# Low parts of weight quarters: a DMA that adds the weights to the negated rounded quarter, in place of a GpSimd subtraction

### What does this kernel compute?

```python
D_MODEL = 1024
D_FF = -(-(8 * D_MODEL) // (3 * 256)) * 256      # 2816

def swiglu_ffn(h, w_in, w_out):
    g, u = jnp.split(h @ w_in, [D_FF], axis=-1)
    return (jax.nn.silu(g) * u) @ w_out
...
    yp = yp + swiglu_ffn(rmsnorm(yp, norm_ffn[i]), w_ffn_in[i], w_ffn_out[i])
    ys = ys + swiglu_ffn(rmsnorm(ys, norm_ffn[i]), w_ffn_in[i], w_ffn_out[i])
```

### What was edited?

For the pairs that aren't the first of the seven-product scheme in their phase (all but 4, 8 and 16: 15 pairs in each layer, 90 quarters in all), ScalarE writes the negative of the rounded quarter into the low tile, and GpSimd then issues a DMA that reads the quarter's weights (256 KB) from HBM again and adds them to that tile. The other 18 quarters keep the subtraction. TensorE waits for the DMA's semaphore, and the staging slot is free once the negative is written, as the DMA doesn't read it.

```diff
+def by_transfer(f):
+    return f >= N_DIRECT and f not in (N_DIRECT, PHASES[1][0], PHASES[2][0])
+
+def negated(l, f):
+    return sum(by_transfer(g) for g in range(FC)) * l + sum(by_transfer(g) for g in range(f + 1))
...
+        def low_of(q, l, f):
+            if q[0] == "S":
+                return q_lo[q], ordinal(l, f)
+            return (q_moved[q], 16 * negated(l, f)) if by_transfer(f) else (q_lo[q], ordinal(l, f) - negated(l, f))
...
             def stage_free(n):
...
                 l, f = SEVEN[n]
+                q = "A12" if n == IN_AT[l][f] else "A22"
                 sp.wait_ge(summed["S3"], ordinal(l, f))
-                sp.wait_ge(q_lo["A12" if n == IN_AT[l][f] else "A22"], ordinal(l, f))
+                if by_transfer(f):
+                    sp.wait_ge(q_neg[q], negated(l, f))
+                else:
+                    sp.wait_ge(*low_of(q, l, f))
...
             def quarter_low(q, l, f):
...
-                pool.wait_ge(q_hi[q], ordinal(l, f))
-                nc.gpsimd.tensor_tensor(lo, wst[:, n % STAGE, c], raw(hi), ALU.subtract).then_inc(q_lo[q], 1)
+                if by_transfer(f):
+                    pool.wait_ge(q_neg[q], negated(l, f))
+                    pool.dma_start(lo, io["w_blocks"][ORDER[n]][:, c], accum_op=ALU.add).then_inc(q_moved[q], 16)
+                else:
+                    pool.wait_ge(q_hi[q], ordinal(l, f))
+                    nc.gpsimd.tensor_tensor(lo, wst[:, n % STAGE, c], raw(hi), ALU.subtract).then_inc(q_lo[q], 1)
...
                 def product(i, q, op, f, bank, fresh):
-                    pe.wait_ge(q_lo[q], o)
+                    pe.wait_ge(*low_of(q, l, f))
...
                 def quarter_high(q, f):
...
                     fn(hi, flat, ACT.Copy).then_inc(q_hi[q], 1)
+                    if q[0] == "A" and by_transfer(f):
+                        fn(lo, flat, ACT.Copy, scale=-1.0).then_inc(q_neg[q], 1)
```

More of the change, by code:

```diff
@@ L421, in build @@
         summed = {q: sem(f"{q}_summed") for q in QUARTERS[3:]}
+        q_neg = {q: sem(f"{q}_hi_negated") for q in QUARTERS[:3]}
+        q_moved = {q: sem(f"{q}_added_to_negated_hi") for q in QUARTERS[:3]}
         gate_half, up_right, hidden_done = sem("gate_halves_added"), sem("up_right_added"), sem("hidden_done")
@@ L2136, in quarter_high @@
                 def quarter_high(q, f):
-                    hi, _, flat = quarter(q, l, f)
+                    hi, lo, flat = quarter(q, l, f)
                     quarter_free(act, q, l, f)
```

### What did one profiled run look like?

The page is one execution under the profiler, slowest core; times in us unless marked ns, Lnnn a source line. Parts: engine busy times, 40 slices in busy tenths (PEclk is TensorE's granted clock), DMA queues, the critical chain, the costliest instruction groups (busy, mean ns, idle before and its releaser), DMA issues.

```text
span 1297.8 us, 23232 instructions
## 1 busy us (share of the span) xinstructions
PE 1265.7 (98%) x9444; PEld 1220.3 (94%) x9444; DVE 839.9 (65%) x1359; ACT 533.2 (41%) x950; POOL 488.2 (38%) x252
## 2 busy tenths in 40 slices
PE   9999999899999999999999999899999999999997
PEld 8888899899999999998899999799999999999996
DVE  4776757981288417858547788578981388428754
ACT  5565545452255314542023344224452255315531
POOL 1000043334344433446665544364434334334440
PEclk9999999999999999999999999899999999999998
DMA  8511122222222322233232333123222222323322
GB/s 311 175 34 50 50 66 82 65 98 85 79 98 86 101 88 72 97 114 105 76 114 70 131 118 120 51 67 119 70 89 97 69 95 98 98 66 98 100 80 74
DMA packets 37610, 121.83 MB, mean 94 GB/s; under 512 B 5649, under 2 KB 9681, under 8 KB 36065
## 3 DMA queue, kind: packets, MB, share of 16 engines
q1 hardware_dynamic: 33680, 107.01, 25.3%
q10 hardware_dynamic: 3824, 13.34, 2.8%
HBM read 112.86 MB, written 9.44 MB: 94 GB/s over the span
## 4 chain that ended last, share of the span: by engine, by line
PE 89%; issue 4%; DVE 3%; POOL 2%; ACT 1%; DMA 0%; POOLq 0%; ACTq 0%; SPq 0%; DVEq 0%
PE ps L662 28%; PE ps L664 27%; PE ps L663 27%; POOL wlo L612 1%; PE ps L791 1%; PE ps L838 1%; PE ps L814 1%; PE ps L1120 1%; ACT whi L2085 1%; PE ps L1127 1%; DVE S L1831 1%; DVE acc L1254 1%; DVE ring_sum L1513 0%; PE ps L1111 0%; PE ps L1147 0%
## 5 line engine op out<-in xcount | busy, mean ns | idle before, releaser
L612 POOL TENSOR_TENSOR wlo<-wst,whi 128x1024 fp32r<-128x1024 f32 x101 | 252.2, 2497 | 353.3 <-ACT whi L2085 350.5
L662 PE MATMUL ps<-hid,whi 128*128 128x288 f32 x704 | 209.8, 298 | 3.8 <-POOL wlo L612 2.9
L662 PE MATMUL ps<-xhi,whi 128*128 128x288 f32 x688 | 209.0, 304 | 1.1 <-DVE wlo L1330 0.7
L663 PE MATMUL ps<-hid,whi 128*128 128x288 f32 x704 | 209.0, 297 | 0.0
L664 PE MATMUL ps<-hid,wlo 128*128 128x288 f32 x704 | 208.9, 297 | 0.0
L663 PE MATMUL ps<-xlo,whi 128*128 128x288 f32 x688 | 202.9, 295 | 0.0
L664 PE MATMUL ps<-xhi,wlo 128*128 128x288 f32 x688 | 202.2, 294 | 0.0
L621 POOL TENSOR_TENSOR wlo<-wst,whi 128x512 fp32r<-128x512 f32 x72 | 105.1, 1463 | 202.8 <-ACT whi L2147 202.8
L2085 ACT ACTIVATE whi<-wst 128x1024 fp32r<-128x1024 f32 x66 | 69.9, 1059 | 170.7 <-PE ps L664 170.7
L662 PEld LDWEIGHTS ps<-hid,whi 128*128 128x128 f32 x704 | 133.1, 189 | 5.7 <-POOL wlo L612 4.3
L662 PEld LDWEIGHTS ps<-xhi,whi 128*128 128x128 f32 x688 | 129.0, 187 | 9.6 <-issue 8.3
(11 more groups left out here) (279 smaller groups left out, 3067.8 us busy)
## 6 DMA issues: line engine op xcount, KB each, us to landing
wst<-w_blocks_in SPq DMA_DIRECT2D x188, 512.0 KB, 3.5
S<-s_in ACTq DMA_DIRECT2D x4, 1024.0 KB, 4.9
s_sample_out<-S ACTq DMA_DIRECT2D x4, 1024.0 KB, 4.3
bias<-bias_in SPq DMA_DIRECT2D x1, 2048.0 KB, 11.2
y_out<-x SPq DMA_DIRECT2D x14, 144.0 KB, 1.9
x<-x_in SPq DMA_DIRECT2D x4, 288.0 KB, 7.0
x<-x_in ACTq DMA_DIRECT2D x4, 288.0 KB, 6.0
ktx<-ktx_in SPq DMA_DIRECT2D x1, 1024.0 KB, 12.7
```

The source lines that it names most:

```text
L612: nc.gpsimd.tensor_tensor(wlo[:, n % RING, :], wst[:, slot, :], raw(whi[:, n % RING, :]), ALU.subtract).then_inc(w_split, 1)
L662: mm(out, stat[0], mov[0], start=start, stop=False, skip_group_check=skip)
L663: mm(out, stat[0], mov[1], start=False, stop=False, skip_group_check=skip)
```

### How long did it take before?

| what | value |
|---|---|
| median of three runs | 1299.27 us (1298.8 to 1299.37) |
| profiled execution | 1299.66 us, span 1297.8 us |
| mean granted TensorE clock | 0.99 |
| TensorE busy | 1265.7 us (98%) |
| VectorE busy | 839.9 us (65%) |
| ScalarE busy | 533.2 us (41%) |
| GpSimd busy | 488.2 us (38%) |
| quarter subtractions on GpSimd, L621 | 108: 72 into `wlo`, 105.1 us busy, and 36 into `more_lo` |
| HBM read | 112.86 MB |

### Did it help?

The kernel needs nearly the same time, 0.28% more.

The changed kernel takes 1302.44 us (median of ten runs, 1301.19 to 1302.81) against 1298.63 us (ten runs, 1297.79 to 1299.37) for the kernel before: ratio 1.0028, 95% interval 1.0018 to 1.0038. It is 3.8 us slower.

The account below looks back on a forecast made before the run. The prediction took TensorE to set the time, and summed 1299.3 us, minus at most 1 given back, plus 0 to 2 added, to 1300 us, range 1296 to 1322.

Parts of the forecast that it names:

- The likeliest case: Whole kernel: time within 0.2% of the kernel before, predicted at 1300 us; chance 0.58.
- a case that had a chance of 0.30: Whole kernel: slower than the kernel before by over 0.2%; chance 0.30.
- the way to slower that the prediction priced: Transfers: issue to landing takes 8 us instead of 5, so all 30 pairs stall about 1.6 us; about 1347 us.
- the sum: Whole kernel: 1299.3 us, minus at most 1, plus 0 to 2, giving 1300 us.
- Taking the subtractions off GpSimd buys almost nothing: L621: 90 quarter subtractions of 1.4 to 1.7 us are off the path; TensorE's 7.2 us of waits are at L612.
- The new chain: Steady pair: rounding, negative, issue and landing fit; 6.4 us from issue to landing against an estimated 4 to 5 us.
- ScalarE absorbs 1.6 us more in a pair: Steady pairs of 11.2 us: added passes cost about 1.6 us of ScalarE, absorbed by idle time, 2.23 us before silu alone.
- Zero to 2 us are added at the starts of phases: Phase starts, where TensorE waits 2.7 us in all for ScalarE's copies: a microsecond or two may be added.
- at most 1 us is given back where GpSimd is free earlier at phase ends: Phase ends: GpSimd's earlier freedom gives back little, at most 1 us.

### Why was the prediction right and where it was wrong?

The measured time, 1302.44 us, lies inside the predicted range of 1296 to 1322 us. The likeliest case, no change at 1300 us, did not come true: the kernel is 3.8 us slower (ratio 1.0028, interval 1.0018 to 1.0038), a case that had a chance of 0.30. That the time fell inside the range is partly luck: the way to slower that the prediction priced was transfers that land late, which did not happen, and what did cost time was in no term of the sum.

**The main cause of the 3.8 us is GpSimd's closing drain,** of which 3.1 us were exposed in the profiled execution. At the end of the program every engine drains its queue before they meet. GpSimd's drain took 1.64 us in the kernel before and 6.65 us after it had issued 90 transfers. Part of the additional 5.0 us is hidden under the wait for the last stores (GpSimd's last operation ended at 1295.5 us, SyncE was done at 1297.5 us), and the other 3.1 us ends the program. With GpSimd's last two operations given to VectorE, so that the drain ran early and under other work, the changed kernel took 1299.96 us and the kernel before, with the same edit, 1299.81 us: the loss was gone, to within some 1.2 us, although all 90 transfers and all 90 passes of ScalarE were still there. With six transfers the drain was 0.5 us longer and the time was that of the kernel before (1298.62 us); with 42 it was 3.5 us longer and the kernel took 1300.41 us.

Point by point:

- *Taking the subtractions off GpSimd buys almost nothing, as TensorE waits for none of them.* Right. TensorE's waits for low parts from GpSimd went from 7.2 to 7.1 us, all at the split of whole blocks, which the change doesn't touch.
- *The new chain (rounding, negative, issue, landing) fits: 6.4 us from GpSimd's issue to TensorE's first use, and 4 to 5 us for the landing.* Right. The transfers landed in 4.4 us (the 60 into `wlo`) and 5.2 us (the 30 into `more_lo`) at the median, the second a little above the estimate. In the pair read, issue to first use was 7.4 us, and no wait for a transfer shows on TensorE.
- *ScalarE absorbs 1.6 us more in a pair.* Right. Its busy time grew by 48.1 us for 30 pairs, 1.6 us each; in the pair read the idle time ahead of the silu shrank from 2.23 to 0.41 us, and the last products of the kernel start at 1285.9 us after and 1286.0 us before.
- *Zero to 2 us are added at the starts of phases, where TensorE waits for ScalarE's copies, and at most 1 us is given back where GpSimd is free earlier at phase ends.* Both came out at next to nothing: the wait for the copies was 2.7 us before and 2.7 us after, and the wait for GpSimd's low parts fell by 0.1 us.
- *The strongest way to slower is a landing of 8 us, which stalls every pair, for 1347 us.* It did not happen; the longest landing of any of the 90 transfers was 6.1 us.
- *Sum: 1299.3 us, minus at most 1, plus 0 to 2.* This is the step that failed. It priced the work from the first product to the last and gave the closing of the program no term. The closing was the one place where the runs show a cost of the change: 5.0 us of drain, 3.1 of them exposed.

The Trainium skill, on the page VectorE: DVE Perf Modes, section The DRAIN you can't avoid, says that the drains which the runtime adds before and after a program are boilerplate, about 12 ns each and constant, on all five engines. Whether the closing drains read here are of that kind is not shown. By length SyncE's could be, at 7 ns; GpSimd's could not, even without its two scalings: 0.1 us with no transfer, and 5.1 us after 90.

### What carries over to other kernels?

Transfers that GpSimd issues leave a bill at the end of the program: here 0.08 to 0.10 us each for up to 42, and 5.0 us for 90. If GpSimd has late work, the bill stands behind it and can end the kernel, as it did here with 42 and 90; if its last work is early, the drain runs under the other engines' work, and here it then cost nothing that could be measured. When two profiles of the same work differ in length and no wait in the changed part differs, compare the last instruction of every engine, down to the closing drains, before looking for contention in the middle.

### What did the runs show of the hardware that was not expected?

**VectorE gets faster when GpSimd stops reading.** VectorE's busy time fell by 49.7 us (839.9 to 790.2) with the same 1359 instructions. These are its groups that gained most, first in the kernel before, then after (line, operation, shapes, count | busy us, mean ns):

```profile
L1538 DVE TENSOR_TENSOR more_lo<-more_sum,more_hi 128x512 fp32r<-128x512 f32 x72 | 81.5, 1131 | 6.0 <-ACT more_hi L2147 1.2 <-DVE ring_sum L1513 0.5
L1482 DVE TENSOR_TENSOR hid<-h,hid 128x576 fp32r<-128x576 f32 x44 | 59.5, 1352 | 9.0 <-ACT hid L2126 9.0
```

```profile
L1564 DVE TENSOR_TENSOR more_lo<-more_sum,more_hi 128x512 fp32r<-128x512 f32 x72 | 51.6, 717 | 7.3 <-DVE ring_sum L1539 0.5 <-DVE more_sum L1539 0.5
L1508 DVE TENSOR_TENSOR hid<-h,hid 128x576 fp32r<-128x576 f32 x44 | 33.2, 754 | 9.1 <-ACT hid L2152 9.1
```

These means mix two lengths, and the kernel before shows both within 9 us, first with GpSimd idle and then beside one of GpSimd's subtractions (start us, us):

```profile
384.97 0.70 DVE L1538 TENSOR_TENSOR more_lo<-more_sum,more_hi 128x512 fp32r<-128x512 f32 x1
...
392.80 1.36 POOL L621 TENSOR_TENSOR wlo<-wst,whi 128x512 fp32r<-128x512 f32 x1 [0.41 <-ACT whi L2147]
...
392.93 1.77 DVE L1538 TENSOR_TENSOR more_lo<-more_sum,more_hi 128x512 fp32r<-128x512 f32 x1
```

The same VectorE subtraction takes 0.70 us with GpSimd idle and 1.77 us beside GpSimd's. In the kernel after, where GpSimd only issues transfers in this stretch, it takes 0.69 us each time. It is a real gain, and it lies off the path: TensorE's wait for this subtraction is in neither list, and the one for the rounded hidden tile's low part (`hid`) is 0.9 us in both. The Trainium skill, on the page SBUF — State Buffer, section Who interferes with whom, states that a VectorE instruction with two inputs in SBUF contends with a GpSimd instruction that reads SBUF; these rows agree.

**32 bytes of address are worth 2.4 us.** An unused tile of 32 bytes in each partition, which moves the tiles allocated after it up by as much, made the kernel before 2.4 us faster (1296.26 against 1298.64 us). A pair of the seven-product scheme then took 11.11 us (GpSimd's first subtraction of a pair starts at 375.50 and, for the next, at 386.60 us) where it took 11.18 us before (377.07 and 388.25 us); over the 36 such pairs this is 2.5 us. Which tile's address matters was not tried. The change itself allocates no tile, so this effect is no part of its 3.8 us.
